# Two sum banks for the value product, two banks in place of three for the woven products

**Profiler page.** One profiled execution on the slowest core, in us unless ns is written; L12 is line 12 of the kernel. 1 busy time (PEld: TensorE's weight loads), 2 busy tenths in 40 slices (PEclk: granted clock), 3 DMA queues, 4 the chain that ended last, 5 costly groups with the idle time before them and its releaser, 6 DMA issues.

```text
span 1451.1 us, 23602 instructions
## 1 busy us (share of the span) xinstructions
PE 1370.9 (94%) x7794; PEld 1166.6 (80%) x7794; DVE 1035.4 (71%) x1467; ACT 896.1 (62%) x1975; POOL 592.4 (41%) x529
## 2 busy tenths in 40 slices
PE   4999897999999999998989999999999999999988
PEld 3887776888888878888878998778888877888767
DVE  4666666677677676553788778978888998888921
ACT  5643333555555455444777777878777887788821
POOL 2120000201201101134577555766665776656831
PEclk8999998999999999999999999999999999999999
DMA  7126556555646556587799876665765655445633
GB/s 278 39 88 226 197 206 207 150 151 152 179 122 168 140 142 174 161 238 234 206 250 266 228 187 169 200 180 158 229 178 161 204 164 160 128 127 158 193 103 109
DMA packets 267536, 254.39 MB, mean 175 GB/s; under 512 B 22448, under 2 KB 198184, under 8 KB 266648
## 3 DMA queue, kind: packets, MB, share of 16 engines
q1 hardware_dynamic: 267416, 252.88, 59.1%
HBM read 165.84 MB, written 87.16 MB: 174 GB/s over the span
## 4 chain that ended last, share of the span: by engine, by line
PE 46%; issue 3%; POOL 2%; DVE 2%; DMA 2%; SPq 2%; ACT 1%; POOLq 0%; DVEq 0%; ACTq 0%
PE c_turn L2149 7%; PE bank L2182 7%; PE bank L2183 7%; PE bank L2184 7%; PE c_o L2162 4%; PE c_score L2137 4%; PE c_score L2138 4%; PE c_o L2163 4%; POOL c_weight L1961 1%; PE bank L2197 1%; DMA gateT<-c_part 1%; PE c_score L2140 1%; DMA c_o_in<-oT 1%; POOL w_w_lo L1395 0%; DVE f_kept L2070 0%
## 5 line engine op out<-in xcount | busy, mean ns | idle before, releaser
L1961 POOL TENSOR_TENSOR c_weight<-cache_k_rows,f_kept 128x512 f32<-128x512 f32 (+2 forms) x320 | 307.2, 978 | 146.3 <-PE c_turn L2149 128.2
L104 PE MATMUL bank<-XH,w_w_hi 128*128 128x512 f32 (+1 forms) x736 | 279.4, 380 | 2.0 <-DVE XL L522 2.0
L2070 DVE TENSOR_TENSOR_SCAN f_kept<-f_keep,f_kept,c_score 128x513 f32<-128x513 f32 x192 | 245.2, 1277 | 27.7 <-ACT cache_k_rows L1990 14.8
L106 PE MATMUL bank<-XH,w_w_lo 128*128 128x512 f32 (+1 forms) x736 | 261.9, 356 | 0.0
L105 PE MATMUL bank<-XL,w_w_hi 128*128 128x512 f32 (+1 forms) x736 | 261.0, 355 | 0.0
L1998 ACT ACTIVATE c_w_hi<-c_turn 128x512 fp32r<-128x512 f32 (+1 forms) x320 | 171.8, 537 | 126.1 <-PE c_turn L2149 123.8
L2078 DVE TENSOR_TENSOR c_w_lo<-c_turn,c_w_hi 128x512 fp32r<-128x512 f32 (+1 forms) x320 | 191.4, 598 | 63.5 <-ACT c_w_hi L1998 61.2
L1987 ACT ACTIVATE f_keep<-c_score 128x512 f32<-128x512 f32 (+2 forms) x320 | 170.5, 533 | 12.4 <-PE c_score L2140 6.2
L1990 ACT ACTIVATE cache_k_rows<-c_score 128x512 f32<-128x512 f32 (+2 forms) x320 | 173.0, 541 | 0.2 <-POOL c_weight L1961 0.2
L2149 PE MATMUL c_turn<-ident,c_weight 128*128 128x128 f32 x1088 | 171.7, 273 | 0.1
L104 PEld LDWEIGHTS bank<-XH,w_w_hi 128*128 128x128 f32 x736 | 142.7, 194 | 20.2 <-issue 2.6
(11 more groups left out here) (257 smaller groups left out, 2973.9 us busy)
## 6 DMA issues: line engine op xcount, KB each, us to landing
f_k<-k_parts SPq DMA_DIRECT2D x80, 256.0 KB, 3.8
f_v<-v_parts SPq DMA_DIRECT2D x80, 256.0 KB, 2.7
w_w_raw<-in_w_in SPq DMA_DIRECT2D x35, 512.0 KB, 4.7
f_q<-q_parts SPq DMA_DIRECT2D x64, 256.0 KB, 4.9
v_parts<-b_vpart SPq DMA_DIRECT2D x16, 512.0 KB, 3.5
c_gate_in<-gateT SPq DMA_DIRECT2D x32, 256.0 KB, 3.7
c_o_in<-oT SPq DMA_DIRECT2D x32, 256.0 KB, 4.1
f_w_raw<-in_w_out SPq DMA_DIRECT2D x16, 512.0 KB, 4.7
```

What stands on the lines that cost most here:

```text
L104: pe.matmul(out, w.hi[n][:, dt, :], xh, start=(dt == 0), stop=False)
L106: last = pe.matmul(out, w.lo[n][:, dt, :], xh, start=False, stop=(dt == DT - 1))
L1961: pool.tensor_tensor(weight[:, u.number % 2, j, 0:n], take[:, j, 0:n], kept[:, j, 1:n + 1], ALU.mult).then_inc(weighted, 1)
L2070: dve.tensor_tensor_scan(kept[:, j, down], keep[:, c % 2, down], score[c % 2][:, 0:1].to_broadcast([P, n]), above, ALU.mult, ALU.bypass).t ...
```

**Timings so far.**

| | kernel before |
|---|---|
| time, median of 3 | 1449.58 us (1449.35 to 1450.74) |
| profiled execution: its time, and the span | 1453.04 us, 1451.1 us |
| TensorE busy, whole span | 1370.9 us (94%) |
| VectorE, ScalarE, GpSimd busy, whole span | 1035.4 us (71%), 896.1 us (62%), 592.4 us (41%) |
| 616 to 692 us, the slots before the first value product: TensorE busy | 22.42 of 24, 23.51 of 25, 23.28 of 27 us |
| 1131 to 1364 us, the heads of the last query range: TensorE, VectorE, ScalarE busy | 226.66, 209.75, 192.64 of 233 us |
| 1400 to 1451 us, the output products at the end: TensorE busy | 45.50 of 51 us |
| TensorE's granted clock, whole span | 0.984 of full speed |

**Task.**

```python
z = einsum('bqhd,bkhd->bhqk', q, k) * HEAD_DIM ** -0.5
log_keep = where(mask, log_sigmoid(-z), 0.0)
after = cumsum(log_keep, axis=3, reverse=True) - log_keep
w = where(mask, exp(log_sigmoid(z) + after), 0.0)
o = einsum('bhqk,bkhd->bqhd', w, v)
mixed = concatenate([sb_o * silu(sb_gate), win_o * silu(win_gate)])
y = x + mixed @ w_out
```

**Patch.** The value products of even heads sum in one PSUM bank and those of odd heads in another, so that a head's first value product waits for the head before the previous one to be emptied. The second bank is the third of those that the woven products went round; they now go round two. There are eight banks in all, and all are in use in both versions.

```diff
@@ class Piece
-        self.bank, self.turn = number % 3, number // 3
+        self.bank, self.turn = number % 2, number // 2
@@ stick_breaking_stage
-        o_ps = ctx.enter_context(nc.psum_tensor("c_o", [P, SB], F32))
-        flow_ps = s.bank
+        o_ps = [ctx.enter_context(nc.psum_tensor("c_o", [P, SB], F32)), s.bank[2]]
+        flow_ps = s.bank[0:2]
-        flow_ready, flow_free = flow.flow_ready, [sem(f"c_flow_free{n}") for n in range(3)]
+        flow_ready, flow_free = flow.flow_ready, [sem(f"c_flow_free{n}") for n in range(2)]
@@ scalar, finish(u)
-                act.activation(o_sum[u.e][HD:P, :], o_ps[HD:P, :], ACT.Copy).then_inc(o_lo_out, 1)
+                act.activation(o_sum[u.e][HD:P, :], o_ps[u.e][HD:P, :], ACT.Copy).then_inc(o_lo_out, 1)
@@ vector, finish(u)
-                dve.tensor_tensor(o_sum[u.e][0:HD, :], o_ps[0:HD, :], o_sum[u.e][HD:P, :],
+                dve.tensor_tensor(o_sum[u.e][0:HD, :], o_ps[u.e][0:HD, :], o_sum[u.e][HD:P, :],
                                   ALU.add).then_inc(o_ready, 1)
@@ tensor, mix(c)
                     if u.diagonal:
-                        after(pe, o_ready, u.head)
+                        after(pe, o_ready, u.head - 1)
-                pe.matmul(o_ps[:, cols], v, w_hi[n][:, cols], start=(u.diagonal and n == 0), stop=False)
-                pe.matmul(o_ps[:, cols], v, w_lo[n][:, cols], start=False, stop=(u.last and n == QB - 1)).then_inc(mixed, 1)
+                pe.matmul(o_ps[u.e][:, cols], v, w_hi[n][:, cols], start=(u.diagonal and n == 0), stop=False)
+                pe.matmul(o_ps[u.e][:, cols], v, w_lo[n][:, cols], start=False, stop=(u.last and n == QB - 1)).then_inc(mixed, 1)
```

**Estimate beforehand.** The prediction took TensorE to bound the kernel through nearly all of the heads' stage, so its idle time counts: 1449.6 - 9 (seams) + 9 (before slot 0) + 3 (row turns) + 3 (end) = 1455.6 us; predicted 1455.5, range 1445 to 1463.

**Effect.** The kernel now needs 0.64% more time.

The changed kernel takes 1456.02 us (median of seven runs, 1452.83 to 1464.81), against 1447.83 us (median of seven, 1446.56 to 1450.74) for the kernel before beside it. The ratio is 1.0064, with a 95% interval of 1.0039 to 1.009: slower by more than 0.2%.

What follows compares the result with a forecast made beforehand.

Steps and rivals of the forecast that it cites:

- 9 us lost in phase 0: Before slot 0, a woven piece must wait for the piece two before it, not three: counted as 9 us lost.
- 3.9 and 4.6 us: Before slot 0, waits forecast for pieces 4 and 6, until the products emptying their new banks (pieces 2 and 4) ran.
- these delays push back the sample's own matmuls and add up: Before slot 0, each wait delays the sample's matmuls, on which VectorE's next emptying hangs, so waits of 3.9 and 4.6 us add.
- a later part would be swallowed by waits for stores: Before slot 0, later bank waits would vanish in waits for stores; about 9 us counted for the whole stretch.
- 9 us gained at the seams between heads: First value products no longer wait for the previous head's bank: 12.0 us in 19 places can go, 9 us counted.
- 3 us off for VectorE: At the heads' seams, 9 us counted instead of 12.0, since VectorE is 90% busy in the last query range.
- 3 us where row turns meet other pieces: Where row turns meet gates, gate matmuls wait for a turn's residual: 1.6 us, with the like ending phase 1, 3 us lost.
- 1.6 us forecast for the first gate of phase 3: Where row turns meet gates, the first gate matmul at 1124.11 must wait for the first turn's residual: 1.6 us lost.
- 3 us at the end: Six output products behind a row turn each wait for ScalarE's copy of the one before: 0.5 us each, 3 us lost.
- The strongest opposite way: Waits before slot 0 mostly swallowed, all 12 us of the seams back: about 1443 us; faster by over 0.2% given 0.2.

**Why the prediction was right.**

**The main cause.** Two banks in phase 0, the stretch between the front stage and the first head, are what makes the change slower. There the woven gate products stand between the attention of the sample frames, VectorE and ScalarE empty their banks late, and a product must now wait for the one two before it instead of three. TensorE waits 12.3 us for VectorE's gate products in six places (1.5 us in one before), and the first head is done 9.4 us later: 6.2 us of that are more idle time, and 3.2 us are the same 538 matmuls taking longer, because the granted clock fell to about 0.5 in three stretches behind these waits. With this stretch alone put back to three banks the kernel took 0.9983 of the time before (0.9965 to 1.0002), where the change took 1.0064; with this stretch alone put on two banks and nothing else changed it took 1.0049 (1.0028 to 1.0071). Both directions say the same.

**9 us lost in phase 0: 9.4 us measured, the right mechanism, the size in part by luck.** The forecast added 3.9 and 4.6 us for the fifth and the seventh gate piece (numbers 4 and 6), whose emptying products ran that much after the pieces had begun before. Measured were 2.57 and 2.52 us there, but also 2.73 us at piece 2 and 3.70 us at piece 7, which it had not named. Against them stand 1.5 us of such waits and 3.7 us in which scores waited for scans, which had been there before; so the idle time grew by 6.2 us only, and the 3.2 us of lower clock, for which the forecast had no term, brought the sum to 9.4. That these delays push back the sample's own matmuls and add up was right: piece 6 began 8.5 us later than before, behind 7.8 us of such waits at pieces 2, 4 and 6. That a later part would be swallowed by waits for stores was wrong in sign for piece 7: its wait is the largest of the change because of a store. The store of piece 3 had been as late in the kernel before (7.9 us after its product, and ScalarE waited 6.73 us for it), but there piece 7 went to another bank.

What binds there is a ring: bank, sigmoid, product, store, buffer, through four engines that each work in the order of the slots. When VectorE's product was put ahead of the sample's work, the first head gained only 2.5 us, and piece 7 waited 9.45 us for a store issued 9.8 us after its data were ready; with that store put ahead of the other transfers too, the first head was 1.2 us behind the kernel before, and the time was level with it (ratio 1.001, 0.9991 to 1.0029).

**9 us gained at the seams between heads: the right mechanism, too large.** A head's first value product waited until the bank of the head before was empty; with two banks all 12.0 us of these waits went. With one sum bank put back in the changed kernel the last head was done 6.9 us later, so that is what the second bank brought. The forecast took 3 us off for VectorE, 90% busy there; measured, the wait of the scores for VectorE's scan was 5.1 us with one sum bank and 11.8 us with two. TensorE that comes sooner to the scores finds the scan not done.

**3 us where row turns meet other pieces: too small, about 5.** Between heads 13 and 15 the change falls back 4.0 us, and 1.4 us at head 23. The 1.6 us forecast for the first gate of phase 3 were 1.54 us. At the end of phase 1 there are two waits, 1.25 us before the sample's second row turn and 1.53 us before the first gate, and ahead of them, between heads 13 and 14, one of 0.67 us for a copy.

**3 us at the end: right, 2.7.** Each output product waits for ScalarE's 0.60 us copy of the one before, of which a row turn hides a part: 6.47 us from turn to turn, 5.91 before.

Sum by the trace: +9.4 before the first head, -0.8 to head 13, +4.0 to head 15, -2.3 to head 22, +1.4 at head 23, -4.6 to head 31, +2.7 to the end, which is +9.8 us counted from the stage's start. Medians differ by 8.2 us, where 5.9 were forecast: the gain at the seams came out 1 to 2 us smaller and the turns 2 us dearer. That 1455.5 was forecast and 1456.02 measured is closer than the sum deserves, because the kernel before took 1449.58 us when the forecast was made and 1447.83 beside the change. The strongest opposite way (the waits of phase 0 swallowed, all 12 us of the seams back) failed on both halves.

Between heads 15 and 22 the change gained 2.3 us and the kernel with phase 0 on three banks 5.0 us, with the same banks in use there; the kernel before with phase 0 alone on two banks gained 2.0 us in it, where nothing differs from the kernel before. Most of this arises between the copies of heads 16 and 17, and it is the clock: for the same 144 matmul records TensorE was busy for 28.43 us in the kernel before and 28.24 in the change, at a granted clock of 0.95 and 0.94, and for 26.65 and 26.90 us in the other two, at 1.00. Why it fell in two of these executions and not in the others stays open: TensorE idled for 2.34 and 2.10 us just before it fell in the two, and for 2.15 and 1.83 us at the same place in the others.

The Trainium skill, "Perfetto Trace Analysis", section "Matmuls", says that independent matmul groups should rotate through different PSUM banks, so that the emptying of one overlaps the matmuls of the next. This case agrees and adds a measure: how many banks a rotation needs is set by the time from a group's last matmul to the end of its emptying, and in phase 0 that is longer than the one piece that a rotation of two leaves: in the change the last matmul of piece 2 ended at 625.5 us and its bank was empty at 635.38 us, 2.5 us after piece 3's last matmul. The Trainium skill, "Perfetto Trace Analysis", section "What "DMA-bound" means", names, for a kernel bound by DMA, the sequencer of the issuing engine as a limit of its own. This kernel as a whole is not bound so (TensorE is busy for 94% of it), but the wait of 9.45 us agrees: the store left SyncE's queue 9.8 us late, and issuing it first brought the first head 5.7 us forward, its faster landing included.

**What to carry to other kernels.**

In this kernel a bank that moves from one stream to another is paid for above all where the stream it leaves is emptied latest, not on average: look up, for each piece, when the one that must now be empty was emptied before, above all in stretches where other work stands on the emptying engine. Handing a buffer over by phase (three banks while they are needed, then the third to the other stream) lost nothing at the start, and the kernel took 0.9983 of the time before (0.9965 to 1.0002): level or a little faster, where the change alone took 1.0064. Where a wait is moved by reordering one engine, follow the ring to the next engine before counting the gain: here VectorE's late product hid a store that another queue issued 9.8 us late.

Count what a wait costs behind it as well: equal busy sums over the whole kernel hid 3.2 us by which the same matmuls took longer in the stretch that decided.

**What was not expected of the hardware.**

A SyncE queue that has nothing to wait for can still hold up a store: in the trace with the gate product first it issued 16 transfers with no gap over 0.1 us from 632.81 to 641.97 us, 0.57 us each on average, and a store whose data were ready at 632.2 us left only then. And a wait that the profile lists as "issue" need not be the engine's own: 12.0 us of it before the value products vanished when the bank they waited for was doubled.
